# A fused two-block transformer in fp32r: where the large SBUF buffers start, modulo 64 bytes

**Profile.** The page is one execution under the profiler, slowest core; times in us unless marked ns, Lnnn a source line. Parts: engine busy times, 40 slices in busy tenths (PEclk is TensorE's granted clock), DMA queues, the critical chain, the costliest instruction groups (busy, mean ns, idle before and its releaser), DMA issues. The chain is left out here.

```text
span 2463.8 us, 33339 instructions
## 1 busy us (share of the span) xinstructions
PE 2370.1 (96%) x13354; PEld 2022.4 (82%) x13354; DVE 1704.4 (69%) x1637; ACT 1009.7 (41%) x1252; POOL 917.0 (37%) x464
## 2 busy tenths in 40 slices
PE   7999899999899999879999999999989999999998
PEld 5888678778679999759999879999856668799997
DVE  5677577872388687778686769687776643596774
ACT  4324343332255344444353454354433332443442
POOL 1220312221148355357445327356221201383551
PEclk9999999999999999989999999999999999999999
DMA  4221222322322332213333232342210112223322
GB/s 150 71 83 53 68 85 85 102 81 94 99 82 91 102 119 87 86 52 120 103 103 102 70 125 90 106 130 73 91 52 21 34 51 91 89 92 105 120 83 72
DMA packets 217548, 216.57 MB, mean 88 GB/s; under 512 B 10577, under 2 KB 214992, under 8 KB 217424
## 3 DMA queue, kind: packets, MB, share of 16 engines
q1 hardware_dynamic: 216880, 214.61, 27.3%
q10 hardware_dynamic: 544, 0.20, 0.0%
HBM read 212.70 MB, written 2.10 MB: 87 GB/s over the span
## 5 line engine op out<-in xcount | busy, mean ns | idle before, releaser
L1168 PE MATMUL bank<-Xhi,whi 128*128 128x256 f32 x1152 | 322.8, 280 | 0.0
L1167 PE MATMUL bank<-Xlo,whi 128*128 128x256 f32 x1152 | 321.6, 279 | 0.0
L1166 PE MATMUL bank<-Xhi,wlo 128*128 128x256 f32 x1152 | 321.6, 279 | 0.0
L610 POOL TENSOR_TENSOR sums<-raw 128x512 f32<-128x512 f32 x72 | 148.4, 2061 | 437.1 <-DMA raw<-in_ffn_post_wg_dram 165.9
L910 ACT ACTIVATE whi<-raw 128x2048 fp32r<-128x2048 f32 x72 | 138.3, 1921 | 373.6 <-PE bank L1174 250.9
L724 ACT ACTIVATE whi<-raw 128x2048 fp32r<-128x2048 f32 x82 | 156.4, 1908 | 307.7 <-PE bank L1174 291.5
L1172 PE MATMUL bank<-xghi,wlo 128*128 128x512 f32 x640 | 258.3, 404 | 24.5 <-DVE xglo L1704 22.6
L1174 PE MATMUL bank<-xghi,whi 128*128 128x512 f32 x640 | 254.3, 397 | 0.0
L583 POOL TENSOR_TENSOR wlo<-raw,whi 128x2048 fp32r<-128x2048 f32 x25 | 121.2, 4847 | 352.9 <-ACT whi L724 352.9
L1693 DVE TENSOR_TENSOR wlo<-raw,whi 128x2048 fp32r<-128x2048 f32 x57 | 133.1, 2335 | 162.7 <-ACT whi L724 162.6
L1166 PE MATMUL bank<-Xhi,sxlo 128*128 128x256 f32 x864 | 244.4, 283 | 0.0
(11 more groups left out here) (334 smaller groups left out, 6068.8 us busy)
## 6 DMA issues: line engine op xcount, KB each, us to landing
raw<-in_ffn_w_up_dram SPq DMA_DIRECT2D x22, 1024.0 KB, 5.1
raw<-in_ffn_pre_wg_dram SPq DMA_DIRECT2D x22, 1024.0 KB, 5.4
raw<-in_ffn_pre_wu_dram SPq DMA_DIRECT2D x22, 1024.0 KB, 5.4
raw<-in_ffn_post_wg_dram SPq DMA_DIRECT2D x22, 1024.0 KB, 5.4
raw<-in_ffn_post_wu_dram SPq DMA_DIRECT2D x22, 1024.0 KB, 5.4
raw<-in_ffn_pre_wd_dram SPq DMA_DIRECT2D x24, 768.0 KB, 4.2
raw<-in_ffn_post_wd_dram SPq DMA_DIRECT2D x24, 768.0 KB, 4.2
raw<-in_w_in_dram SPq DMA_DIRECT2D x14, 1024.0 KB, 5.0
```

The source lines that it names most:

```text
L610: nc.gpsimd.tensor_tensor(s1, a21, a22, ALU.add).then_inc(adds_done[h], 1)
L1166: nc.tensor.matmul(bank, wl, x, start=first, stop=False, skip_group_check=True)
L1167: nc.tensor.matmul(bank, w, xl, start=False, stop=False, skip_group_check=True)
L1168: return nc.tensor.matmul(bank, w, x, start=False, stop=last, skip_group_check=True)
```

**Starting point.**

- median of 3 runs: 2465.43 us (2465.18 to 2465.66)
- profiled execution: own time, span: 2465.55 us, 2463.8 us
- mean granted TensorE clock: 0.985 of full speed
- PE (matmul) busy: 2370.1 us, 96%
- PEld (weight load) busy: 2022.4 us, 82%
- DVE / ACT / POOL busy: 1704.4 / 1009.7 / 917.0 us
- HBM traffic: 87 GB/s over the span

**Task.**

```python
def first_block(x, ...):
    z = rmsnorm(x, pre_mix_g) @ w_in                    # 1024 -> 3584
    mix = concat([hgrn2_mixer(...), gate_b * causal_dwconv(gate_c * conv_h)]) @ w_out
    x = x + rmsnorm(mix, post_mix_g)
    u = causal_dwconv(rmsnorm(x, pre_ffn_g) @ ffn_w_up) # 1024 -> 2 * 2816
    return x + rmsnorm((silu(gate) * val) @ ffn_w_down, post_ffn_g)

def swiglu(u, wg, wu, wd):                              # 1024 -> 2816 -> 1024
    return (silu(u @ wg) * (u @ wu)) @ wd

def second_block(x, ...):
    for l in range(2):
        h = h + 0.5 * swiglu(rmsnorm_2(h, ...), ...)    # FFN 1, FFN 3
        h = h + (pool_mixer(...) if l == 0 else mla_attention(...))
        h = h + 0.5 * swiglu(rmsnorm_2(h, ...), ...)    # FFN 2, FFN 4
        if l == 0: k_nope, k_rope, v = mla_shared_kv(h, ...)
    return rmsnorm_2(h, final_norm)
```

**Patch.** The small tables are allocated ahead of the large buffers, a gap of 96 bytes follows them, and gaps of 32 bytes stand before `Xhi0`, before `sxhi0`, before `Xhi2` and before what follows `Xlo3` (`rope_kv`, `chi`). `y1_gap` grows by 32 bytes. After it `xT` to `work`, `xghi`, `ahi`, the buffers of the first block and of attention, `sxhi`, `sxlo`, `sums`, `kept0`, `chi` and `clo` start on multiples of 64 bytes; `Xhi`, `Xlo` and `Y1` start 32 bytes past one. No instruction is added, removed or moved.

```diff
--- before.py
+++ after.py
@@ -138,15 +138,6 @@
             return ctx.enter_context(nc.semaphore(name))
 
 
-        xT = sb("xT", [P, DT * T])
-        raw = sb("raw", [P, 2 * UNIT])
-        whi = sb("whi", [P, 2 * UNIT], F32R)
-        wlo = sb("wlo", [P, 2 * UNIT], F32R)
-        R = sb("R", [P, T])
-        acc = sb("acc", [P, T])
-        sq = sb("sq", [P, 2 * T])
-        work = sb("work", [P, 6 * T])
-        Tt, At, Ut = (work[:, 2 * j * T:2 * (j + 1) * T] for j in range(3))
         cols = sb("cols", [P, NVEC])
         cw = sb("cw", [P, 3 * 2 * FT])
         ident = sb("ident", [P, P])
@@ -161,6 +152,17 @@
         negmax = sb("negmax", [P, 8])
         rowinv = sb("rowinv", [P, 8])
         rowsum = sb("rowsum", [P, 8])
+
+        sb("gap", [P, 24])
+        xT = sb("xT", [P, DT * T])
+        raw = sb("raw", [P, 2 * UNIT])
+        whi = sb("whi", [P, 2 * UNIT], F32R)
+        wlo = sb("wlo", [P, 2 * UNIT], F32R)
+        R = sb("R", [P, T])
+        acc = sb("acc", [P, T])
+        sq = sb("sq", [P, 2 * T])
+        work = sb("work", [P, 6 * T])
+        Tt, At, Ut = (work[:, 2 * j * T:2 * (j + 1) * T] for j in range(3))
 
         flex = ExitStack()
         xghi = sb("xghi", [P, DT * T], F32R, flex)
@@ -191,10 +193,14 @@
         flex.close()
         f2 = ExitStack()
         Xhi, Xlo = [None] * 4, [None] * 4
+        x_gaps = [32, 0, 32, 0]
         for j in range(2):
+            if x_gaps[j]:
+                sb(f"x_gap{j}", [P, x_gaps[j] // 4], F32, f2)
             Xhi[j] = sb(f"Xhi{j}", [P, 7 * HT], F32R, f2)
             Xlo[j] = sb(f"Xlo{j}", [P, 7 * HT], F32R, f2)
         sxhi, sxlo = [None] * 2, [None] * 2
+        sb("sx_gap", [P, 8], F32, f2)
         sxhi[0] = sb("sxhi0", [P, 3 * 512], F32R, f2)
         sxlo[0] = sb("sxlo0", [P, 3 * 512], F32R, f2)
         low = ExitStack()
@@ -224,8 +230,11 @@
         oTlo = sb("oTlo", [P, NH * T], F32R, ot)
         ot.close()
         for j in range(2, 4):
+            if x_gaps[j]:
+                sb(f"x_gap{j}", [P, x_gaps[j] // 4], F32, f2)
             Xhi[j] = sb(f"Xhi{j}", [P, 7 * HT], F32R, f2)
             Xlo[j] = sb(f"Xlo{j}", [P, 7 * HT], F32R, f2)
+        sb("c_gap", [P, 8], F32, f2)
         kv = ExitStack()
         rope_kv = sb("rope_kv", [P, 2 * T], F32, kv)
         kvt = sb("kvt", [P, 2 * T], F32, kv)
@@ -236,7 +245,7 @@
         sxlo[1] = sb("sxlo1", [P, 3 * 512], F32R, f2)
         f2.close()
         y1 = ExitStack()
-        y1_gap = sb("y1_gap", [P, 2 * 7 * HT], F32, y1)
+        y1_gap = sb("y1_gap", [P, 2 * 7 * HT + 8], F32, y1)
         Y1 = sb("Y1", [P, 7 * T], F32, y1)
         y1.close()
         at = ExitStack()
```

**Effect.** New time over old: 0.9979, so close to no change.

| | before | after |
|---|---|---|
| median | 2465.18 us (13 runs) | 2459.72 us (13 runs, 2458.02 to 2460.96) |
| ratio, 95% interval | | 0.9979 (0.9972 to 0.9986) |
| span of the profiled execution | 2463.8 us | 2457.8 us |
| PE / PEld busy | 2370.1 / 2022.4 us | 2362.9 / 2028.6 us |
| DVE / ACT / POOL busy | 1704.4 / 1009.7 / 917.0 us | 1705.4 / 1011.1 / 914.6 us |

What follows compares the result with a forecast made beforehand. TensorE was taken to set the time. Gains of 24 and 8.6 us less a 2.3 us loss gave net 30 us, less some 4 us for waits: predicted 2439 us, range 2431 to 2466.

Steps and rivals of the forecast that it cites:

- What bounds the kernel: Inside one seven-product FFN: TensorE busy 376.58 of 380 us, so matmul time per piece counts; the change touches only addresses.
- 512 columns, equal remainders are faster: 512-column products against whi and wlo: both operands at 0 modulo 64, about 4,030 matmuls at 6 ns, 24 us gained.
- 256 columns, different remainders are faster: Seven-product matmuls of X against the sums, 3 x 864: different remainders modulo 64 gain 3.3 ns each, 8.6 us.
- The loss at 512 columns: 384 plain FFN matmuls pairing X at 32 with sums and chi at 0: lose 6 ns each, 2.3 us.
- the waits: Stages where TensorE waits for splits and norms anyway (the xghi rows): some 4 us taken off the net gain.
- The strongest way to the other side: Weights at 0 cost 395 ns whatever moves: 1,344 512-column products rise 6 ns, 256-column ones win nothing; 2473 us, no separate chance.

**Why the prediction was wrong.**

**The main cause.** The forecast held that the two operands of a matmul, the moving activations and the weights, suit each other by the remainders of their addresses modulo 64 bytes. It is modulo 256. The change's 32-byte gaps add up, so that `chi` lies 128 bytes past a multiple of 256 counted from `whi`, X2 and X3 lie 96 past one, and the buffers with sums of weights 64 and 128. With gaps that brought all of these to 0 and X to 32 modulo 256, with every remainder modulo 64 as in the change, the kernel took 2440.66 us against 2459.72 for the change and 2465.18 before. The forecast was 2439: the gains per matmul were sized about right, but the rule said wrongly which buffers would have them. As sums of distances by group the change brought 16 us of wins and 10 us of losses, so that it came out only 5.5 us faster.

**What bounds the kernel.** The forecast said that TensorE sets the time and that the change acts through the cost of a single matmul. That held: the distances (from one matmul's start to the next one's), summed over the groups that changed, fell by 6.2 us and the span of the profiled execution by 6.0. The other engines' busy times moved by 2.4 us at most.

**512 columns, equal remainders are faster.** The forecast counted 6 ns for each of about 4,030 matmuls against `whi`, 24 us. For `xghi`, `ahi` and the `cq` products, which do lie at 0 modulo 256, it was right: 233.4 to 227 or 228 ns. `oT`, 64 bytes past a multiple of 256 from `whi`, got part of it (228.9). The 1,056 `chi` products, at 128, got nothing: 233.1 to 232.8 ns. Moving `chi`, `clo` and the sums behind them by 128 bytes, to 0, brought them to 227.8 ns. So this step failed for a quarter of its matmuls, 6 us.

**256 columns, different remainders are faster.** The forecast had 2,592 matmuls of X against the sums win 8.6 us. That was 3.3 ns each by the records; by distance it would have been 2.8 ns, 7.3 us. They won 3.9: 119.7 to 118.1 ns, not 116.9. Only X2 and X3 against the first buffer of sums (96 and 64) lie the 32 bytes apart that the trace before had for X against `whi`, and these took the least, 117.3 ns; the other three pairings took 118.1 to 118.7. With X at 32 from all weights they took 116.7 ns.

**What the forecast left out.** X against `whi`, the largest group, was taken as untouched, because its offset modulo 64 stays the same. It lost 6.3 us: 116.9 to 118.7 ns. Moving X2 and X3 back to 32 modulo 256, and nothing else by its remainder modulo 256, brought it to 116.8 ns and the kernel to 2451.96 us. X0 and X1, whose remainder never changed, were slowed by the others as well: 118.5 ns, against 117.4 before and 116.7 after that move.

**The loss at 512 columns, and the waits.** That the plain first products of X lose 2.3 us against the sums and `chi` was right: 2.4. Of the 11.5 us that `xghi` and `xglo` won by distance (1,888 x 6.1 ns) 5 were given back in the few long distances that the mean leaves out; TensorE's waits for `wlo` from VectorE alone rose from 1.9 to 5.7 us. The forecast had taken off 4. That size is one trace's: over all five kernels with these buffers at 0, 5 to 9 us were given back.

**The strongest way to the other side.** The forecast's rival was that weights on multiples of 64 are what costs 6 ns, whatever moves against them. `xglo` against `whi`, both on such multiples now, fell from 398 to 392 ns a record, so it is not that. (It counted 1,344 products for this, those against the sums; with the 96 against `chi` they are 1,440, 8.6 us instead of 8.1.)

**How it could have been seen.** In the kernel before its large groups had only two differences between a moving operand and its weights, 0 and 32 modulo 256. A rule modulo 64 and one modulo 256 fit its rows equally well, and the sizes of the gaps in the diff, added up, show that the change makes the differences 64, 96 and 128, for which no row had a price.

The Trainium skill ("TensorE: Matmul & The Clock Gate", "Step-by-step: what each phase is for") says that the next tile's weights load while the current matmul runs. The trace agrees: in the kernel before, the load of the weights of the `alo` matmul that starts at 600.27 us begins at 600.04, together with the matmul ahead of it, and takes 0.19 us. The same section of the Trainium skill says that this load "doesn't steal SBUF read bandwidth from the running matmul". The measurements here do not fit that well: by the two addresses alone the distance is 227 or 233 ns at 512 columns, 116.7 or 120.0 ns at 256. That the two reads get into each other's way is an inference from this; no run shows it directly.

**What to carry to other kernels.**

Where TensorE sets the time, count the distances between starts, not the durations of records, and look at them by pair of moving operand and weights: here the same instruction cost up to 3% more by the two buffers' addresses. For fp32r matmuls that each load new weights, as here, put weights and 512-column operands at the same remainder modulo 256, and try 256-column operands 32 bytes past it, all blocks alike; check the running sum of all gaps and sizes, since one gap shifts every buffer behind it. A rule read from a trace holds only for the differences that occur in that trace.

**What the runs showed of the hardware.**

Distance by the moving operand's address less that of the weights, modulo 256, in fp32r, over all kernels timed here, in groups of 100 matmuls and more (records at the full granted clock make up nearly all of them):

| columns | 0 | 32 | 64 | 128 | 192 |
|---|---|---|---|---|---|
| 512 | 226.7 to 228.1 ns | 233.1 to 233.4 | 228.9 to 230.0 | 232.4 to 232.8 | 233.0 |
| 256 | 119.7 to 120.0 ns | 116.7 to 116.9 | | | |

The values at 32 for 256 columns are those of kernels in which all X blocks have that difference from `whi`. Where blocks with different ones take turns, all of them are slower (118.5 ns for blocks at 32 beside blocks at 96), so a matmul's distance depends on those around it as well. A nanosecond stays unexplained at 256 columns: in the kernel before, X0 and X1 against `whi` took 117.4 ns and X2 and X3 116.4, all four at 32.

Of the reason for the 256 bytes the runs show nothing but the period: 0 and 256, 32 and 288, and 128 and 384, give the same distances to within 0.5 ns. Where the weights themselves lie made no difference in the one case that there is: the tables and the gap put in front of `whi` move it by 3,456 bytes, 128 modulo 256, and `chi` at difference 0 from it takes 227.1 ns there and 227.2 with `whi` where it was. Whether the running matmul's weights or the next one's are meant is open too: at the change from one buffer of weights to another the distance went by the next weights in the kernel before (235.0 and 228.0 ns), and not in the kernel with `chi` moved (226 ns before weights 192 bytes off). What physically stands behind it stays open.
